# Paged decode attention on TensorE: two page groups a step, alternating between output partition halves

### What is the reference?

```python
ckv_past = cache_kv_latent[l][page_table].reshape(Bs, past_len, KV_RANK)   # KV_RANK = 256
kr_past = cache_k_rope[l][page_table].reshape(Bs, past_len, B_ROPE_DIM)    # 32
...
s_past = (jnp.einsum('bqhc,blc->bhql', q_lat, ckv_past) + jnp.einsum('bqhr,blr->bhql', q_rope, kr_past)) * scale
s_new = ...
pr = jax.nn.softmax(jnp.concatenate([s_past, s_new], axis=-1), axis=-1)
o_lat = (jnp.einsum('bhql,blc->bqhc', pr[..., :L], ckv_past.astype(f32))
         + jnp.einsum('bhql,blc->bqhc', pr[..., L:], ckv.astype(f32)))
```

### What does the change do?

One `d_scores` step now takes groups 2g and 2g+1, and waits for both ring slots first; its six products go in the order j = 0, 1, 2 with the two partition halves alternating inside. One `d_values` step does the same with its eight products. The side list has 66 steps in place of 74, so all side steps are spread anew: the score steps fall behind positions 0, 1, 3 and 5, the value steps behind 21, 23, 24 and 26, and the first prompt attention step behind position 30, where it was 39. VectorE's and ScalarE's parts run once a step. The gathers on GpSimd and their waits on `d_keys` and `d_rows` are untouched.

```diff
@@ -1307,9 +1307,9 @@
 
             return ap[:, it, HALO:HALO + OWN] if it < H else ap[:, :, 0:HALO]
 
-        side = [("d_scores", 0, g) for g in range(NG)]
+        side = [("d_scores", 0, g) for g in range(NG // 2)]
         side += [("d_new", 0, 0), ("d_top", 0, 0), ("d_spread", 0, 0)] + [("d_fold", 0, b) for b in range(4)]
-        side += [("d_sums", 0, 0)] + [("d_values", 0, g) for g in range(NG)] + [("d_turn", 0, 0)]
+        side += [("d_sums", 0, 0)] + [("d_values", 0, g) for g in range(NG // 2)] + [("d_turn", 0, 0)]
         for it in range(NIT + 1):
             if it < NIT:
                 side += [("scores", it, 0)]
@@ -1342,15 +1342,16 @@
             if what == "d_scores":
                 if g == 0:
                     pe.wait_ge(d_q, 1)
-                elif g % 2 == 0 and g >= 4:
-                    pe.wait_ge(d_cp, g // 2 - 1)
-                pe.wait_ge(s_keys[g % NSLOT], 16 * GP * (g // NSLOT + 1))
-                f = g % 2
+                elif g >= 2:
+                    pe.wait_ge(d_cp, g - 1)
+                for f in range(2):
+                    pe.wait_ge(s_keys[f], 16 * GP * (g + 1))
                 for j in range(3):
-                    last = pe.matmul(PS[6 + g // 2 % 2][HD * f:HD * f + HD], q_dec[0:KC, j],
-                                     keysT[g % NSLOT][0:KC, j], start=(j == 0), stop=(j == 2),
-                                     skip_group_check=True)
-                last.then_inc(d_keys, 1)
+                    for f in range(2):
+                        last = pe.matmul(PS[6 + g % 2][HD * f:HD * f + HD], q_dec[0:KC, j], keysT[f][0:KC, j],
+                                         start=(j == 0), stop=(j == 2), skip_group_check=True)
+                        if j == 2:
+                            last.then_inc(d_keys, 1)
             elif what == "d_new":
                 pe.wait_ge(d_cp, 3)
                 for f in range(2):
@@ -1395,14 +1396,16 @@
                     pe.wait_ge(d_np, 1)
                     pe.matmul(SCORES[0:QS, 0:RANK], nprob[0:TS], nat[0:TS, TT - 1], start=True, stop=False,
                               skip_group_check=True)
-                pe.wait_ge(s_rows[g % 2], 16 * (g // 2 + 1))
-                f = g % 2
+                for f in range(2):
+                    pe.wait_ge(s_rows[f], 16 * (g + 1))
                 for u in range(4):
-                    x = 8 * (g // 2) + 2 * u + f
-                    last = pe.matmul(SCORES[half_rows(f), 0:RANK], dprob[x // HALF][:, x % HALF],
-                                     rows_ring[g % 2][:, u], start=(g == 1 and u == 0),
-                                     stop=(g >= NG - 2 and u == 3), skip_group_check=True)
-                last.then_inc(d_rows, 1)
+                    for f in range(2):
+                        x = 8 * g + 2 * u + f
+                        last = pe.matmul(SCORES[half_rows(f), 0:RANK], dprob[x // HALF][:, x % HALF],
+                                         rows_ring[f][:, u], start=(g == 0 and f == 1 and u == 0),
+                                         stop=(g == NG // 2 - 1 and u == 3), skip_group_check=True)
+                        if u == 3:
+                            last.then_inc(d_rows, 1)
 
         def decode_dve(dve, what, g):
             if what == "d_scores":
@@ -1410,11 +1413,10 @@
                     dve.tensor_copy(q_dec[0:KC, :, 0:QS].rearrange("p j (h t) -> p j h t", h=H),
                                     qcat[0:KC, :, :, HALO + OWN:NO])
                     dve.memset(q_dec[0:KC, :, QS:HD], 0.0).then_inc(d_q, 1)
-                if g % 2:
-                    dve.wait_ge(d_cp, g // 2 + 1)
-                    at = MAX_AT + g // 2
-                    dve.tensor_reduce(stat[:, at:at + 1], wide_scores[:, 512 * (g // 2):512 * (g // 2 + 1)], AX_X,
-                                      ALU.max).then_inc(d_mx, 1)
+                dve.wait_ge(d_cp, g + 1)
+                at = MAX_AT + g
+                dve.tensor_reduce(stat[:, at:at + 1], wide_scores[:, 512 * g:512 * (g + 1)], AX_X, ALU.max
+                                  ).then_inc(d_mx, 1)
             elif what == "d_new":
                 dve.wait_ge(s_nm, 16)
                 dve.wait_ge(d_mm, 1)
@@ -1448,7 +1450,7 @@
                                   ).then_inc(d_step, 1)
                 dve.wait_ge(d_sum, 1)
                 dve.reciprocal(recip, TURNS[:, 0:QS]).then_inc(d_rec, 1)
-            elif what == "d_values" and g == NG - 1:
+            elif what == "d_values" and g == NG // 2 - 1:
                 dve.wait_ge(d_rows, NG)
                 for f in range(2):
                     ins = dve.tensor_copy(o_dec[half_rows(f)], SCORES[half_rows(f), 0:RANK])
@@ -1462,11 +1464,11 @@
                 ins.then_inc(d_out, 1)
 
         def decode_act(act, what, g):
-            if what == "d_scores" and g % 2:
-                act.wait_ge(d_keys, g + 1)
-                at = 512 * (g // 2)
+            if what == "d_scores":
+                act.wait_ge(d_keys, 2 * g + 2)
+                at = 512 * g
                 nc.scalar.copy(tiled(wide_scores[:, at:at + 512], 4),
-                               PS[6 + g // 2 % 2].rearrange("p (k u) -> p u k", u=4)).then_inc(d_cp, 1)
+                               PS[6 + g % 2].rearrange("p (k u) -> p u k", u=4)).then_inc(d_cp, 1)
             elif what == "d_spread":
                 act.wait_ge(d_bias, 1)
                 act.wait_ge(d_cp, NG // 2)
```

### Where does the old version spend its time?

One profiled execution on the slowest core, in us unless ns is written; L12 is line 12 of the kernel. 1 busy time (PEld: TensorE's weight loads), 2 busy tenths in 40 slices (PEclk: granted clock), 3 DMA queues, 4 the chain that ended last, 5 costly groups with the idle time before them and its releaser, 6 DMA issues. The chain is left out here.

```text
span 799.9 us, 15166 instructions; the slowest of 8 cores (765.9 to 799.9 us)
## 1 busy us (share of the span) xinstructions
PE 714.9 (89%) x6622; PEld 582.3 (73%) x6622; DVE 318.7 (40%) x705; ACT 162.3 (20%) x304; POOL 73.5 (9%) x154
## 2 busy tenths in 40 slices
PE   3799999989997778989988999899898979999996
PEld 3589999952454444577755877697687878999996
DVE  4747564225685311233244342435323134444202
ACT  6411010054333011121201321122213111111001
POOL 2200000035000333000200000000000001111000
PEclk9999999978555877757995797679969689999999
DMA  8222221221000221200300000000000599889800
GB/s 266 101 67 92 67 92 59 75 79 59 9 0 2 60 61 55 84 2 28 109 29 1 2 2 2 1 2 2 2 1 2 154 324 366 269 279 314 314 1 29
DMA packets 20171, 69.25 MB, mean 87 GB/s; under 512 B 3592, under 2 KB 4395, under 8 KB 20105
## 3 DMA queue, kind: packets, MB, share of 16 engines
q1 hardware_dynamic: 17417, 59.36, 22.7%
q0 software_dynamic: 2688, 8.92, 3.6%
HBM read 67.26 MB, written 1.01 MB: 85 GB/s over the span
## 5 line engine op out<-in xcount | busy, mean ns | idle before, releaser
L242 PE MATMUL bank<-normed_hi,w_in_hi 128*128 128x344 f32 x240 | 80.6, 336 | 17.5 <-DVE w_in_lo L470 10.8
L1852 PE MATMUL bank<-ffn_in,ffn_w 128*128 128x140 f32 (+1 forms) x704 | 85.3, 285 | 1.9 <-DVE ffn_in L1982 1.9
L1852 PEld LDWEIGHTS bank<-ffn_in,ffn_w 128*128 128x128 f32 x704 | 85.1, 193 | 2.1 <-DVE ffn_in L1982 2.1
L244 PE MATMUL bank<-normed_lo,w_in_hi 128*128 128x344 f32 x240 | 78.5, 327 | 0.0
L243 PE MATMUL bank<-normed_hi,w_in_lo 128*128 128x344 f32 x240 | 78.4, 327 | 0.0
L242 PEld LDWEIGHTS bank<-normed_hi,w_in_hi 128*128 128x128 f32 x240 | 46.7, 194 | 20.5 <-DVE w_in_lo L470 10.8
L243 PEld LDWEIGHTS bank<-normed_hi,w_in_lo 128*128 128x128 f32 x240 | 46.7, 195 | 0.0
L244 PEld LDWEIGHTS bank<-normed_lo,w_in_hi 128*128 128x128 f32 x240 | 46.7, 195 | 0.0
L1499 PE MATMUL bank<-latentsT,queries_catT 96*128 96x512 f32 x72 | 42.0, 728 | 0.0
L1852 PE MATMUL bank<-inner,ffn_w 128*128 128x138 f32 x352 | 41.7, 280 | 0.0
L1852 PEld LDWEIGHTS bank<-inner,ffn_w 128*128 128x128 f32 x352 | 41.6, 190 | 0.0
(11 more groups left out here) (294 smaller groups left out, 1167.4 us busy)
## 6 DMA issues: line engine op xcount, KB each, us to landing
ffn_w<-in_w_up SPq DMA_DIRECT2D x44, 512.0 KB, 5.8
ffn_w<-in_w_down SPq DMA_DIRECT2D x16, 704.0 KB, 8.9
w_in_raw<-in_w_in SPq DMA_DIRECT2D x21, 512.0 KB, 4.7
xT_raw<-in_xT SPq DMA_DIRECT2D x8, 516.0 KB, 11.5
ffn_w<-in_w_out SPq DMA_DIRECT2D x8, 512.0 KB, 10.2
constants<-in_c_const SPq DMA_DIRECT2D x1, 631.5 KB, 17.1
fresh<-in_c_fresh SPq DMA_DIRECT2D x1, 576.0 KB, 5.6
residual<-in_x_own SPq DMA_DIRECT2D x1, 560.0 KB, 9.2
```

What stands on the lines that cost most here:

```text
L242: pe.matmul(out, w[0], x[0], start=first, stop=False)
L244: return pe.matmul(out, w[0], x[1], start=False, stop=last)
L1852: last = pe.matmul(bank[:, 0:n], w[:, k], v, start=(k == 0 and half == 0), stop=(k == blocks_of(x) - 1 and (kind != "down" or half == 1)))
```

### How long did it take before?

| | |
|---|---|
| time, median of 3 | 803.92 us (800.36 to 809.25) |
| the profiled execution: its own time, span of the slowest core | 801.68 us, 799.9 us |
| spans of the 8 cores | 765.9 to 799.9 us |
| mean granted TensorE clock, slowest core | 0.849 |
| busy over the span: PE, weight loads, VectorE, ScalarE, GpSimd | 89%, 73%, 40%, 20%, 9% |
| PE busy from 262 to 560 us (298 us) | 263.55 us |
| idle of PE from 262 to 600 us that ended in nothing that the profile shows ("issue"), all before L1150 | 13.5 us, 20 times |
| idle of PE there that ended on VectorE's strand_r, strand_oq, states | 9.5, 7.2, 2.7 us |
| cached_rows gather, from issue to landing, median | 4.5 us |
| first and last decode score product start | 265.8 and 333.4 us |

### What happened to the run time?

New time over old: 1.0107, so slower.

The changed kernel takes 813.89 us (median of 20, 805.93 to 853.09) against 804.13 us (20 executions of the kernel before): a ratio of 1.0107, 95% interval 1.0068 to 1.0147. It is 1.1% slower. Medians stand over all executions, ratios over undisturbed ones alone; two kernels further down ran where executions of one kernel differed by several per cent, so for them only the profiled execution's time is used.

The account below looks back on a forecast made before the run. PE was taken to bound the stage. Scores 4 us net and values 3 us net gained, less 1 to 2 us of exposed VectorE waits, summed to -5 us: 803.9 to 799 us, range 788 to 816.

Parts of the forecast that it names:

- The overlap of the two output halves: Decode products on PE: alternating halves nearly halves both groups, about 13 us off the scores and 7 off the values.
- the rival that deep products do not overlap: Products 96 and 128 rows deep: no overlap, key waits on top, about 15 us, 819 us; no separate chance given.
- The scores: Score steps: PE waits some 10 us for keys, cycles take 14 to 17 us, about 4 us net gained.
- the 13.5 us of issue idle: PE idle while gathers run: 13.5 us, claimed to be mostly hidden in the waits for keys.
- The values: Value steps: each waits perhaps 1.5 us for its 4.5 us gathers, leaving 3 us net gained.
- Fewer side steps expose waits on VectorE: Between the recurrence's products: fewer side steps expose 1 to 2 us of waits on VectorE.
- The clock after pauses: Score products after a pause run at half clock, 5.38 against 2.79 us.

Follow-up runs that it names:

- two kernels further down: The changed kernel without the six key refills alone, 777.93 us, and without the six row refills alone, 797.49 us, each by its profiled execution.

### Why was the prediction wrong?

The forecast was 799 us, 5 us less than before; the measured time is 813.89 us, 1.1% more. The range, 788 to 816 us, held the number, but the time moved the other way. The main cause of the slowdown: a paired step frees both slots of a two-slot ring at once and the next pair follows before they are full again, so that TensorE stands idle for the gathers and then works at half clock. Without any refills the changed kernel takes 761.4 us, 52.5 us less; the kernel before gains only 22.7 us from the same cut (781.5 us). The refills' cost therefore grew by 30 us, more than the 20 us that the change gains when nothing waits (17 of them in the decode products of core 5).

**The overlap of the two output halves: right.** The forecast read it from two groups of equal shape in the recurrence, 0.88 us with one half and 0.68 us with both. Measured, 12 instructions of the score product take 2.80 us at full clock where 6 took 2.79 us, and without refills the scores fall from 22.3 to 11.2 us of TensorE. That is full overlap for 96 rows deep as well, and the rival that deep products do not overlap is out. The Trainium skill's page "TensorE: Matmul & The Clock Gate", section "Part 3: Packing small matmuls — row/col tiling", says that matmuls on different tiles of the array run at once, with 2.38 times for three column tiles of 32 columns; the trace agrees with about 2 for two tiles of 64.

**The scores: the waits right, what they would hide wrong.** The forecast said that the second step would wait some 10 us, that steps would come every 14 to 17 us, partly at half clock, and that 4 us would be left. The wait was 10.67 us. The steps began at 268.1, 282.4, 301.9 and 318.8 us, that is 14.3, 19.4 and 16.9 us apart. From the first score product to the first U product (L1228), the stretch took 70.4 us on core 5 where it had been 69.4, and 71.0 on core 7 where it had been 70.2. It now also holds 1.4 us of short products that came behind L1228 before, so next to nothing was left of the 4 us on these cores; on cores 4 and 6 it grew by 4.5 and 6.3 us. The step that failed is that the 13.5 us of issue idle would be mostly hidden in the waits. It stayed, with 14.0 us on core 5 and 13.9 in the scores of core 7 where it had been 13.5, and the 10.7 us came on top.

**The values: the term that was mis-sized most.** The forecast gave 7 us to the overlap and took back 1.5 us a step, 3 us net. The waits were 4.1, 2.8 and 1.6 us (8.6 together, up to 12.6 on core 0), and the products ran largely at half clock: 3.65 us for 16 instructions in the first step, 3.66 us behind the wait of 4.1 us, 2.97 us behind that of 2.8 us, and 1.94 us behind that of 1.6 us. The first step had no wait for rows ahead of it, and takes 3.65 us without refills as well: the shorter list moved it close behind a wait of 2.46 us for VectorE, and its granted clock is 0.50, where all value steps of the kernel before had 1.00 on core 5. Together the products kept 12.2 us of the 15.4. That is 3.2 us gained and 8.6 lost: 5 us worse, where 3 better was forecast. The forecast had set the 4.5 us from issue to landing of one gather against the work between steps; a pair needs two, and from its release (about 375.2 us) to the next pair's start (381.96 us) 6.8 us passed. Without the row refills alone the kernel took 797.5 us in its profiled execution, 16 us less; without the key refills alone 777.9 us, 35 us less.

**Fewer side steps expose waits on VectorE: about nothing.** One to two microseconds more were forecast. On core 7, idle that ended on strand_r went from 9.5 to 4.9 us, on strand_oq from 7.2 to 7.0, on states from 2.7 to 4.1, 3.4 us less in sum; but issue idle ahead of the product that waits for strand_r (L1228) rose from 0.2 to 4.0 us. That idle belongs to the new spread and not to the gathers: it is still 4.0 us without refills, and 0.2 us with all steps back in their old places. It is a small term either way.

**Only the slowest core was read.** The forecast took its terms from core 7. Over cores 4 to 7 the score stretch grew by 3 us in the mean and the values lost 6, close to the 8 us by which the median span of these cores grew (795.2 to 803.5 us). Cores 0 to 3 had no issue idle worth the name before and were 24 us shorter (770.9 against 795.2 us, medians). The pairing cost them 22 to 24 us in the scores alone (core 0 from 43.4 to 67.6 us, core 2 from 43.6 to 65.5), as waits for keys of 28.1 us where core 2 had 1.8, so that in place of four slow cores there are eight. The slowest, 811.5 us, lies 8 us above the medians of both halves, and part of that is chance: core 7, from which all was read, took 800.8 us where it had taken 799.9. Between the first U product and the first value step core 5 spent 22.9 us at a granted clock of 0.58 and core 7 17.2 us at 0.97, on the same work.

**Where the steps stand decides whether there is a loss.** With the same paired, alternating steps put back to about the places that they had before, and all other steps too, the kernel took 801.7 us (ratio to the kernel before 0.9966, 0.9927 to 1.0005): 12 us better than the changed kernel, yet no measured gain. There the key waits fell to 15.1 us on core 0, but the issue idle of core 5 rose to 22.7 us. A pair still releases both slots together, so a refill of 11 us has to fit between two steps. With the places of the change and no alternation the kernel took 818.7 us, so in this schedule the alternation itself is worth about 5 us of its 17. That is also the time that the forecast gave to its rival, no overlap at all (819 us), though only the sum is shown to agree.

**The clock after pauses** was in the forecast for the scores and not for the values. The trace shows it in both (granted clock 0.54 in the second score step of core 5, 0.50 in its second value step): at half clock (1.2 GHz) an alternated pair takes about as long as two single steps at full clock (5.39 us against twice 2.79, 3.65 against twice 1.93). The Trainium skill's page "TensorE: Matmul & The Clock Gate", section "HAM oscillation — how this bites in real kernels", tells the same of a matmul kernel whose compute bursts are shorter than the waits for data between them: each burst starts at the low clock. The trace agrees, with 5.11 us right after the pause of 10.67 us and 2.80 us before it.

What stays open: what the issue idle is. It appears while keys are gathered and is not among the longest waits of cores 0, 5 and 7 when they are not, in both kernels; that PE's instructions are fetched late beside the gathers fits this, but was not isolated, nor why it strikes one half of the cores. It is not tied to the core numbers: on the chip where the kernel without the row refills ran, it was cores 0 to 3 that had it. A ring of three or four slots, the obvious thing to try against the waits, was not tried.

### What carries over to other kernels?

Before two steps on a ring of two buffers are merged, set the refill of both (measured here: 11 us from release to use for keys, 6.8 us for rows) against the work that lies between two merged steps, not against the work that the merge saves: where the refill is longer, a faster step only waits longer. A list that is spread evenly moves everything when its length changes, so the distance between buffer users must be worked out anew. And a gain that is earned right behind a long pause was earned at half clock here, which ate a factor of two whole (5.39 us against twice 2.79).

### What did the runs show that was not expected?

The cores of one chip pay for the same gathers in different ways, as waits that bear the gather's name or as idle that the profile puts down to nothing ("issue"). In the changed kernel core 2 waited 28.1 us for keys and core 5 only 10.7, but with 14.0 us of issue idle; the sums, 28.1 and 24.7 us, are alike, so a saving on one kind of idle time may show up as the other. When the pairs stood at about their old places, these were 15.1 us of waits on core 0 and 22.7 us of issue idle on core 5.

Gathers can cost a kernel far more than the waits that bear their name: without the refills the kernel before is 22.7 us faster, while its waits on keys were 2.4 us or less on every core. All of the gain came on cores 4 to 7, the ones with the issue idle: their median span fell from 795.2 to 771.7 us, that of cores 0 to 3 did not fall (770.9 and 776.6 us). On core 7, 13.5 us were issue idle, and the score products alone went from 27.1 to 22.3 us, as none of them then ran at half clock.
